# An eleventh weight slot in a two-layer kernel with a mixture of experts, and loads that wait for single slots

## The edit

The ring gets an eleventh slot, `SPARE`. Its room comes from the scratch that was kept for GpSimd's DMAs and that no DMA of this kernel uses. In a layer the spare slot holds first chunk 0 of the input projection, then chunk 9 (the second half of `w_out`), and then the gate weights of expert 4, the first expert of the third pair, which are loaded once chunk 9 is used. From there on the ten other slots are the ring, and every later load sits one slot further on than before. A unit's two slots can therefore come from two units, and each of its loads waits for its own slot only. The chunks and the first units have other slots than before, so the order in which the first part loads them changes too: down of the first pair comes first, gate of the second pair last but one.

```diff
--- before.py
+++ after.py
@@ -45,7 +45,8 @@
 NCHUNK = 10
 HEADS = 2 * FH + MH
 
-SLOT_OF = [6, 7, 0, 1, 2, 3, 4, 5, 6, 7]
+SPARE = 2 * UNITS
+SLOT_OF = [SPARE, 5, 6, 7, 0, 1, 2, 3, 4, SPARE]
 GROUPS, DONE, PAIRS, FINAL = ENTRIES, ENTRIES + 1, ENTRIES + 2, ENTRIES + 3
 
 COLS = [[(0, 512)], [(512, 772), (2308, 2316)], [(2828, 3340)], [(3340, 3596)], [(772, 1284)],
@@ -92,6 +93,12 @@
 
     r, what = divmod(i, 3)
     return ((r + 1, "gate"), (r, "down"), (r + 1, "up"))[what]
+
+
+def slot_of(i, q):
+
+    j = 2 * i + q
+    return j if j <= SPARE else (j - 1) % (2 * UNITS)
 
 
 def soft_up_to(j):
@@ -144,7 +151,7 @@
             return ctx.enter_context(nc.semaphore(name))
 
 
-        ring = sb("ring", [P, 2 * UNITS, KT * CH])
+        ring = sb("ring", [P, 2 * UNITS + 1, KT * CH])
         x = sb("xres", [P, TT, D])
         xf = x[:, :, :].rearrange("p t d -> p (t d)")
         arena = sb("arena", [P, KT * WIDE])
@@ -275,7 +282,8 @@
 
         x_in, pos_in = sem("x_in"), sem("pos_in")
         chunk_in = [sem(f"chunk_in{c}") for c in range(NCHUNK)]
-        expert_in = [sem(f"expert_in{u}") for u in range(UNITS)]
+        expert_in = [sem(f"expert_in{u}") for u in range(2 * UNITS)]
+        spare_in, third_in = sem("spare_in"), sem("third_in")
         par_issued = sem("par_issued")
         par_in, wr_in, ln_in, ln_unit = sem("par_in"), sem("wr_in"), sem("ln_in"), sem("ln_unit")
         inv_ready, ident_ready = sem("inv_ready"), sem("ident_ready")
@@ -353,21 +361,26 @@
                     sp.dma_start(s[:, :, at:at + b - a], src).then_inc(chunk_in[c], 16)
                     at += b - a
 
-            def load_pair(l, u, part, e):
-
-                w = {"gate": "w_gate", "up": "w_up", "down": "w_down"}[part]
+            def weights(l, part, e):
+
+                rows = slice(e, e + 1) if isinstance(e, int) else bass.ds(e, 1)
+                return A["w_" + part][l].rearrange("e (p k) n -> e p (k n)", p=P)[rows].rearrange("a p n -> (a p) n")
+
+            def load_expert(l, i, q, part, e):
+
+                sp.dma_start(ring[:, slot_of(i, q), :], weights(l, part, e)).then_inc(expert_in[i % (2 * UNITS)], 16)
+
+            def load_unit(l, i, part, e):
+
                 for q in range(2):
-                    rows = slice(e[q], e[q] + 1) if isinstance(e[q], int) else bass.ds(e[q], 1)
-                    src = A[w][l].rearrange("e (p k) n -> e p (k n)", p=P)[rows]
-                    sp.dma_start(ring[:, 2 * u + q, :],
-                                 src.rearrange("a p n -> (a p) n")).then_inc(expert_in[u], 16)
+                    load_expert(l, i, q, part, e[q])
 
             def load_last(l, e):
 
-                for half, landed in ((0, expert_in[2]), (1, last_half)):
+                for half, landed in ((0, expert_in[7]), (1, last_half)):
                     for q in range(2):
                         src = A["w_down"][l].rearrange("e (p f) n -> e p f n", p=P)[bass.ds(e[q], 1)]
-                        sp.dma_start(ring[:, 4 + q, :].rearrange("p (f n) -> p f n", f=FT)[:, :, half * CH:(half + 1) * CH],
+                        sp.dma_start(ring[:, slot_of(3 * FIRST + 2, q), :].rearrange("p (f n) -> p f n", f=FT)[:, :, half * CH:(half + 1) * CH],
                                      src.rearrange("a p f n -> (a p) f n")[:, :, half * CH:(half + 1) * CH]).then_inc(landed, 16)
 
             load_chunk(0, 0)
@@ -375,61 +388,75 @@
             sp.wait_ge(par_issued, 1)
             done = 0
             for l in range(DEPTH):
-                for c in range(0 if l else 2, 8):
+                for c in range(0 if l else 2, 9):
                     if l > 0:
-                        used, n = ((up_used, done_but_1), (down_used, done_but_1), (up_used, done), (down_used, done))[c // 2]
+                        used, n = ((up_used, done_but_1), (up_used, done_but_1), (up_used, done_but_1), (gate_used, done),
+                                   (down_used, done_but_1), (up_used, done), (up_used, done), (down_used, done), (down_used, done))[c]
                         sp.wait_ge(used, n)
                     load_chunk(l, c)
-                for c in (8, 9):
-                    sp.wait_ge(proj, NCHUNK * l + c - 7)
-                    load_chunk(l, c)
-                for u, (part, e) in enumerate((("gate", (0, 1)), ("up", (0, 1)), ("gate", (2, 3)))):
-                    sp.wait_ge(proj, NCHUNK * l + 2 * u + 4)
-                    load_pair(l, u, part, e)
+                sp.wait_ge(proj, NCHUNK * l + 1)
+                load_chunk(l, 9)
+                for n, i, part, e in ((4, 3, "down", (0, 1)), (6, 0, "gate", (0, 1)), (8, 1, "up", (0, 1))):
+                    sp.wait_ge(proj, NCHUNK * l + n)
+                    load_unit(l, i, part, e)
                 sp.wait_ge(squared, 9 * (l + 1))
                 sp.wait_ge(pv_done, HEADS * (l + 1))
-                load_pair(l, 4, "up", (2, 3))
+                load_unit(l, 4, "up", (2, 3))
+                sp.wait_ge(proj, NCHUNK * l + 9)
+                load_unit(l, 2, "gate", (2, 3))
                 sp.wait_ge(proj, NCHUNK * l + 10)
-                load_pair(l, 3, "down", (0, 1))
+                sp.dma_start(ring[:, SPARE, :], weights(l, "gate", 4)).then_inc(spare_in, 16)
+
+                def used_by(i):
+
+                    if i < 2:
+                        return (gate_used, up_used)[i], 0
+                    r, part = load_at(i - 2)
+                    return {"gate": gate_used, "up": up_used, "down": down_used}[part], r
+
+                def freed_by(i, q):
+                    j = 2 * i + q
+                    return (j - SPARE if j > 2 * SPARE else j - SPARE - 1) // 2
 
                 def load_next(i, r0=None):
 
-                    r, part = load_at(i)
+                    r, part = load_at(i - 2)
                     e = (2 * r, 2 * r + 1)
-                    old, freed = load_at(i - UNITS)
-                    n = done + old + 1
                     if r0 is not None:
                         e = [sp.value_load(tabi[0:1, bass.ds(2 * r0 + 2 * r + q, 1)], min_val=0, max_val=NE - 1)
                              for q in range(2)]
-                        n = n + r0
-                    sp.wait_ge({"gate": gate_used, "up": up_used, "down": down_used}[freed], n)
-                    load_pair(l, (i + 2) % UNITS, part, e)
-
-                def load_pieces(i, pieces, part_free, used, part_in):
-
-                    r, part = load_at(i)
-                    u = (i + 2) % UNITS
-                    n = KT * CH // pieces
-                    for at in range(pieces):
-                        last = at == pieces - 1
+                    for q in range(2):
+                        used, old = used_by(freed_by(i, q))
+                        n = done + old + 1
+                        sp.wait_ge(used, n if r0 is None else n + r0)
+                        load_expert(l, i, q, part, e[q])
+
+                def load_pieces(loads, pieces, part_free, used):
+
+                    for at, (k0, k1) in enumerate(pieces):
+                        last = at == len(pieces) - 1
                         if last:
                             sp.wait_ge(used, done + 1)
                         else:
-                            sp.wait_ge(part_free, (pieces - 1) * l + at + 1)
-                        for q in range(2):
-                            src = A["w_" + part][l].rearrange("e (p k) n -> e p (k n)", p=P)[2 * r + q]
-                            sp.dma_start(ring[:, 2 * u + q, at * n:(at + 1) * n], src[:, at * n:(at + 1) * n]).then_inc(
-                                expert_in[u] if last else part_in, 16)
-
-                load_pieces(3, 4, gate_part, gate_used, early_in)
-                load_pieces(4, 2, up_part, up_used, half_in)
-                for i in range(5, 3 * FIRST):
+                            sp.wait_ge(part_free, (len(pieces) - 1) * l + at + 1)
+                        cols = slice(k0 * CH, k1 * CH)
+                        for i, q, part_in, full in loads:
+                            r, part = load_at(i - 2)
+                            sp.dma_start(ring[:, slot_of(i, q), cols], weights(l, part, 2 * r + q)[:, cols]).then_inc(
+                                expert_in[i] if last else part_in, full if last else 16)
+
+                load_pieces(((5, 1, early_in, 32), (6, 0, half_in, 16)), ((0, 2), (2, 4), (4, 6), (6, 8)), gate_part, gate_used)
+                load_pieces(((6, 1, half_in, 16), (7, 0, third_in, 16)), ((0, 4), (4, 8)), up_part, up_used)
+                r, part = load_at(7 - 2)
+                sp.wait_ge(gate_used, done + 2)
+                load_expert(l, 7, 1, part, 2 * r + 1)
+                for i in range(8, 3 * FIRST + 2):
                     load_next(i)
                 sp.wait_ge(table_ready, l + 1)
                 groups = sp.value_load(tabi[0:1, GROUPS:GROUPS + 1], min_val=1, max_val=2)
                 with sp.Fori(0, groups) as i:
                     r0 = sp.snap(BODY * i)
```

(18 more changed lines are left out.)

## What the kernel has to compute

```python
def expert_ffn(xb, wg, wu, wd):
    return (jax.nn.silu(xb @ wg) * (xb @ wu)) @ wd
...
for l in range(DEPTH):
    mix = token_mixer(x, positions, w_in[l], ..., w_out[l])
    x = layer_norm(ALPHA * x + mix, ln1_g[l], ln1_b[l])
    ffn = hier_moe(x, w_grp[l], b_grp[l], w_exp_router[l], b_exp_router[l],
                   w_gate[l], w_up[l], w_down[l])
    x = layer_norm(ALPHA * x + ffn, ln2_g[l], ln2_b[l])
```

## The kernel as it stood

| | |
|---|---|
| time, median of 3 runs | 1315.77 us (lowest 1314.01) |
| the profiled execution | 1314.36 us, span 1312.2 us |
| TensorE busy | 1228.1 us (94%), mean granted clock 0.986 |
| VectorE, ScalarE, GpSimd busy | 272.1, 145.0, 71.4 us |
| moved by DMA | 444.93 MB, mean 339 GB/s |
| TensorE's wait for w_down, w_gate | 23.6 us in 13 waits, 17.8 us in 12 |
| first layer: attention part, expert part | 0 to about 210 us, 210 to about 655 us |
| second layer: attention part, expert part | about 655 to 855 us, 855 us to the end |

### Its profile

One profiled execution on the slowest core, in us unless ns is written; L12 is line 12 of the kernel. 1 busy time (PEld: TensorE's weight loads), 2 busy tenths in 40 slices (PEclk: granted clock), 3 DMA queues, 4 the chain that ended last, 5 costly groups with the idle time before them and its releaser, 6 DMA issues.

```text
span 1312.2 us, 14033 instructions
## 1 busy us (share of the span) xinstructions
PE 1228.1 (94%) x5242; PEld 565.3 (43%) x5246; DVE 272.1 (21%) x800; ACT 145.0 (11%) x367; POOL 71.4 (5%) x151
## 2 busy tenths in 40 slices
PE   8999999999999998898899999999999998898895
PEld 6675565333333333332377755733333332232232
DVE  1135353111111111111211442521111111111114
ACT  1223211000000000000022331210000000000000
POOL 1100101000000000000001000000000000000001
PEclk9999999999999999999999999999999999999998
DMA  8923634999999999999994116389999999999993
GB/s 274 394 77 128 257 129 183 426 428 427 429 429 425 429 429 426 428 428 428 369 378 160 48 81 256 129 316 429 429 427 428 427 428 429 427 428 429 428 417 130
DMA packets 64091, 444.93 MB, mean 339 GB/s; under 512 B 12432, under 2 KB 16672, under 8 KB 39968
## 3 DMA queue, kind: packets, MB, share of 16 engines
q1 hardware_dynamic: 57600, 443.66, 81.9%
q10 hardware_dynamic: 6432, 0.44, 0.4%
HBM read 443.03 MB, written 1.05 MB: 338 GB/s over the span
## 4 chain that ended last, share of the span: by engine, by line
PE 70%; DMA 24%; DVE 3%; issue 1%; ACT 1%; SPq 0%; POOL 0%; DVEq 0%
PE ps L1420 21%; DMA ring<-in_w_down_dram 20%; PE ps L1442 13%; PE ps L1201 13%; PE ps L1192 6%; PE ps L1397 6%; DMA ring<-in_w_gate_dram 3%; PE ps L1387 2%; PE ps L1239 2%; DVE bufr L1121 1%; PE ps L1430 1%; DMA ring<-in_w_in_dram 1%; PE ps L1267 1%; PE ps L1216 1%; PE ps L1153 1%
## 5 line engine op out<-in xcount | busy, mean ns | idle before, releaser
L1442 PE MATMUL ps<-ring,bufr 128*64 128x512 f32 x1024 | 233.4, 609 | 40.2 <-DMA ring<-in_w_down_dram 23.6
L1420 PE MATMUL ps<-ring,bufh 128*64 128x512 f32 x1024 | 228.0, 598 | 10.2 <-DMA ring<-in_w_gate_dram 10.2
L1420 PE MATMUL ps<-ring,bufb 128*64 128x512 f32 x960 | 228.0, 598 | 7.9 <-DMA ring<-in_w_gate_dram 7.6
L1442 PEld LDWEIGHTS ps<-ring,bufr 128*64 128x64 f32 x1024 | 80.4, 140 | 171.1 <-issue 144.0
L1420 PEld LDWEIGHTS ps<-ring,bufh 128*64 128x64 f32 x1024 | 73.3, 138 | 161.2 <-issue 150.9
L1420 PEld LDWEIGHTS ps<-ring,bufb 128*64 128x64 f32 x960 | 72.8, 138 | 140.3 <-issue 131.9
L1201 PE MATMUL ps<-ring,arena 128*128 128x512 f32 (+2 forms) x320 | 115.1, 511 | 0.0
L1397 PE MATMUL ps<-xres,bufr 128*128 128x512 f32 x240 | 111.0, 605 | 0.0
L1119 DVE TENSOR_TENSOR xres<-xres,ps 128x512 f32<-128x512 f32 x32 | 22.0, 687 | 414.7 <-PE ps L1420 414.7
L1192 PE MATMUL ps<-arena,ring 128*128 128x256 f32 x384 | 86.6, 381 | 1.3 <-DMA ring<-in_w_in_dram 1.3
L1201 PEld LDWEIGHTS ps<-ring,arena 128*128 128x128 f32 x320 | 59.4, 190 | 42.3 <-issue 38.3
(11 more groups left out here) (282 smaller groups left out, 777.3 us busy)
## 6 DMA issues: line engine op xcount, KB each, us to landing
ring<-in_w_up_dram SPq DMA_DIRECT2D x64, 2048.0 KB, 30.5
ring<-in_w_gate_dram SPq DMA_DIRECT2D x60, 2048.0 KB, 30.0
ring<-in_w_down_dram SPq DMA_DIRECT2D x56, 2048.0 KB, 30.8
ring<-in_w_in_dram SPq DMA_DIRECT2D x12, 2048.0 KB, 18.3
ring<-in_w_down_dram SPq DMA_DIRECT2D x16, 1024.0 KB, 12.4
ring<-in_w_out_dram SPq DMA_DIRECT2D x4, 2048.0 KB, 17.1
ring<-in_w_gate_dram SPq DMA_DIRECT2D x16, 512.0 KB, 6.7
ring<-in_w_in_dram SPq DMA_DIRECT2D x2, 1040.0 KB, 13.9
```

Of the source, the lines that this page charges most:

```text
L1420: last = t.matmul(ps[bank][64 * q:64 * q + 64, :], rows[q][:, k, 0:SLOTS], slot(2 * (i % UNITS) + q)[:, k, :], start=(k == 0), stop=(k == ...
L1442: last = t.matmul(ps[6 + half][64 * q:64 * q + 64, :], hT[:, f, 64 * q:64 * q + 64], w[:, f, half * CH:(half + 1) * CH], start=(f == 0), s ...
```

## A guess before measuring

The prediction took the expert stage's weight stream as the bound: one slot less saves 4.9 us a layer, 9.8 us in two, so 1315.8 - 9.8 = 1306 us, between 1302 and 1311.

## Timing with the edit

New time over old: 0.995, so faster.

The changed kernel took 1306.98 us (median of 6 runs, 1303.8 to 1309.24) against 1314.8 us (median of 6) for the kernel before in the same comparison. One of those six took 2603.12 us: it is no part of the ratio, without it their median is 1314.01 us, and as it was also one of the three in the table before, the 1315.77 us there is the higher of the other two. The ratio is 0.995 with a 95% interval of 0.9935 to 0.9964: 6.6 us less by the rounded ratio, between 4.7 and 8.5, and 7.0 by the medians 1314.01 and 1306.98. The profiled execution took 1309.24 us, its span is 1307.1 us, 5.1 less than before. (Scatter between executions of one kernel is as large: the spans of the changed kernel's six runs lie between 1301.6 and 1307.1 us.)

The account below looks back on a forecast made before the run.

Parts of the forecast that it names:

- The weight stream bounds the expert part: Expert stage of each layer: full DMA engines at 427 to 430 GB/s need 29.4 us per expert pair, TensorE about 26.2.
- The main cause: one slot less in the stream, because it is filled ahead of it: Expert stage: one slot, 2.097 MB, moves ahead of the stream to mostly idle engines, ending each layer 4.9 us earlier.
- The engines are already full: Expert stage: from about 213 us the DMA engines are full, so one slot less saves 2.097 / 428 = 4.9 us.
- Single-slot waits bring nothing of their own, as the engines are full: Weight loads of the expert stage: waiting for single slots adds no gain, since the engines are already full.
- A late arrival in the new order: Rival, expert stage's start or second projection: TensorE and stream start held 5 to 8 us a layer, about 1319 us; no separate chance.

## Afterwards

### Why the prediction was right, and what its arithmetic missed

The prediction was 1306 us in a range of 1302 to 1311, no change beyond 2%; measured were 1306.98 us, ratio 0.995. The forecast of a small gain through a shorter weight stream was right. Its size was too high: 9.8 us forecast, 6.6 measured, and 9.8 lies outside the interval of 4.7 to 8.5. That the time forecast is within 1 us of the measured one is partly luck. It was counted from 1315.8 us, while the executions of the kernel before that enter the ratio have a median of 1314.01 us, and 1314.01 - 9.8 = 1304.2.

"Stream time" in what follows is the time from SyncE's first load of an expert part to the end of TensorE's last wait for w_down in it, read from the one profiled execution of each kernel.

**The weight stream bounds the expert part: right.** Before and after, the DMA engines move 425 to 430 GB/s through nearly all of it, and each layer's last wait for data is one of TensorE for w_down. A figure of the Trainium skill bears on this rate: "HBM Reference", section "Specifications (TRN2)", says that a core that streams alone reaches about 425 GB/s, bounded by its 16 DMA engines. This trace agrees with the figure, with 425 to 430 GB/s in its plateau; what bounds the rate there no run here shows.

**The main cause: one slot less in the stream, because it is filled ahead of it: right, and shown.** With everything of the change kept, but the spare slot filled only when the stream begins, the kernel took 1312.14 us, a ratio of 0.999 to the kernel before (0.9978 to 1.0002); filled ahead it is 0.995 (0.9935 to 0.9964). So 0.4%, about 5.3 us, of the 6.6 us hang on when that one load goes out. The stream times put it lower: 408.05 us in the mean of the layers with the late filling, 406.25 with the early one, so 1.8 us a layer or 3.6 in all. That is 3.1 us a layer short of a slot, and 2.2 of these are found in two places where the kernel that fills early moved less. In the first 30 us of its streams it moved 304 and 315 GB/s for 10 us and 405 and 404 for 20, against 330 and 336 and then 420 with the late filling; and 60 to 90 us after the start 411 and 417, against 427. In the profile of the changed kernel that load goes out at 176 us, into a stretch in which the engines were busy for 0.29 to 0.31 of the time before. Where the stream has work all the time, a slot is worth its full length: the kernel before with nine slots filled ahead and not ten (1318.51 us) has a stream of 413.0 us, the changed kernel with its spare slot filled late, ten ahead, one of 408.05 us. Neither stream fell under 375 GB/s in any 1 us between 15 and 100 us after its start. The 4.95 us between them is what 2.097 MB at 428 GB/s takes, 4.9 us, though the two also differ in the order of their loads.

**"The engines are already full": the term that was too large.** The sum took the stream as unbroken from its first load, so that a slot less meant 4.9 us less. Measured were 4.0 us a layer between the profiled executions: 2.2 in the first (409.77 us before, 407.54 after) and 5.7 in the second (410.71 and 405.02). At its beginning the stream is not bound by the DMA engines but by the slots that TensorE gives back. TensorE frees six slots in 26.2 us and the engines fill six in 29.4, so a reserve of issued loads grows only by 3.2 us a pair, from nothing. The spare slot is given up after its first use, at the third pair's gate, and so one load fewer has been issued from there on: eleven slots instead of twelve by 261 us. That takes 4.9 us from a reserve that isn't there yet, and the stream stands without work for moments, with 295 to 311 GB/s at 282 to 284 us and 246 at 924 us. Over the 30 us around each dip it moved 411 and 417 GB/s where the kernel before moved 428, and 30 x (1 - 411/428) = 1.2 us and 30 x (1 - 417/428) = 0.8 us were lost so. In the first layer the gain is 2.7 us short of the 4.9; where the other 1.5 us went isn't settled, and the second layer gained more than the forecast, against a stream of the kernel before that had gaps of its own there (287 GB/s in the lowest 1 us, at 880 us). When the spare slot was filled once more and given up a turn of the ring later, when the reserve is larger, 428 GB/s stood in both places and the kernel took 1303.34 us, 10.0 us under the kernel before (ratio 0.9924, interval 0.9904 to 0.9944). That is the whole of the forecast sum, though the agreement is partly luck: that kernel's streams were 5.9 us a layer shorter than before, 1 us more than a slot, and the runs don't separate where that last microsecond comes from.

**Single-slot waits bring nothing of their own, as the engines are full: not shown, and the reason fails at the stream's beginning.** With the single-slot waits and the new order, but the spare slot filled at the start of the stream, the time was within 0.2% of the kernel before. Its stream was 2.2 us a layer shorter all the same: it moved 330 and 336 GB/s in the two layers' first 10 us and the kernel before 295 and 311, and it has no gap like the one of 287 GB/s that the kernel before has 23 us after the start of its second stream. How much of that comes from the slot queued whole at the start, and how much from the waits, the runs don't separate, since the waits alone, with ten slots, weren't tried. From the numbering of the ring they can differ from pair waits only while the ring turns over to the shifted numbering. That is from 235 to 261 us in the changed kernel's first layer, where the two loads of a unit go out up to 10 us apart and the stream is short of free slots.

**A late arrival in the new order, which would have held TensorE by 5 to 8 us a layer: didn't come.** TensorE's waits for w_down and w_gate fell from 41.4 to 34.0 us, and there is none in the first layer before 460 us; the second layer's first part, from its first projection to the stream's first load, took 857.45 - 658.93 = 198.5 us before and 856.39 - 657.81 = 198.6 after.

**What stays open.** Giving up the scratch with nothing in its place read 0.16% slower (interval 0.06 to 0.25%), with the same stream times. If that is real, its 2 us more than cover the difference between twice the stream's gain (8 us) and the 6.6 us measured. It would fit that all four kernels without the scratch took 1.4 to 3.1 us more than twice the change of their streams says, and the one other kernel that was tried with the scratch kept (nine slots filled ahead) 0.6 less. The scatter of the spans of one kernel, 5.5 us from lowest to highest, is too wide for one profile to show it, and no run shows how the scratch would cost time. In the changed kernel's profile a further 1.7 us went to the clock: after the second layer's last wait for w_down the 32 products took 8.78 us, and 7.09 us in the kernel before, and the granted clock of the stretch from 1260 to 1280 us is 0.91 against 1.00, after a wait of 2.0 us in both.

### What to carry to other kernels

Where a weight stream sets the end, each buffer filled before it starts was worth its bytes over the rate here, but only where the stream didn't run out of free buffers afterwards. Before counting on the whole value, add up at the stream's beginning what has been issued against the next release: the queue has to hold more work than the time to that release. A buffer that is lent for the start is then better given back only when the reserve of issued loads has grown beyond its own load time: here one turn of the ring later was enough.

### What was not expected of the hardware

The busy share of the DMA engines can hide a stream that runs short. At 237 us the changed kernel's share is 1.00 while it moves 328 GB/s, and over the 30 us around a gap the share reads 0.99 at 411 GB/s against 1.01 at 428. In single microseconds it fell with some gaps (0.80 and 0.73 at 282 and 283 us, for 311 and 295 GB/s). The bytes per time show every one of these, the share only some.

How the first loads were queued showed in the rate too. The two kernels whose streams begin with a whole load of 2048 KB moved 330 to 336 GB/s in their first 10 us, and the four whose streams begin with pieces of 512 KB, issued as TensorE freed them, 295 to 315 GB/s.
